# HGRN2 + GLA decoder layer: the samples' projections moved between the second steps' last outputs, a second value buffer, an earlier readout copy and a finer state wait

## What was changed

- TensorE: in steps with b = 1 (and a previous step), `pe_sample` x = 0 runs ahead of `pe_output` 2 and x = 1 ahead of `pe_output` 3; both ran behind `pe_a`. `pe_ga(4)` of step 1 goes with them.
- VectorE: `dve_raw` of the two goes ahead of `dve_og` 2 and 3. ScalarE: `act_ga(4)` goes ahead of square 2, the first activations of x = 0 ahead of `act_silu_r` 3.
- The HGRN values of the samples get a second buffer, in the space of `wga`, since the outer products that read the old values now come after the new values are written; it is cleared once in step 4.
- `dve_so` x = 1 (the readout's copy out of PSUM) runs ahead of the small key operations and of `keT` 0 and 1.
- `pe_output` waits for the first of the two state conversions of the previous step (SbA), and no longer for the second (SbL), which that output does not read.

```diff
--- before.py
+++ after.py
@@ -142,7 +142,12 @@
     Eb = [sb.alloc(f"Eb{h}", [128, 4, 128], F32) for h in range(3)]
     gaT = sb.alloc("gaT", [128, TT], BF16)
     wlr = sb.alloc("wlr", [128, 512], BF16)
+    wga_at = sb.cur
     wga = sb.alloc("wga", [128, 240], BF16)
+    after_wga = sb.cur
+    sb.cur = wga_at
+    s_v = [[s_v[0], sb.alloc("s_v0o", [128, 256], BF16)], [s_v[1]]]
+    assert sb.cur == after_wga
     keT = [sb.alloc(f"keT{h}", [128, 512], BF16) for h in range(3)]
     QE = [sb.alloc(f"QE{h}", [128, 4, 128], BF16) for h in range(3)]
     kd = [sb.alloc(f"kd{h}", [128, 4, 128], BF16) for h in range(3)]
@@ -611,19 +616,19 @@
             pe_fm(e, p, "Gr", 0)
             if group_at(i) is not None:
                 pe_outer(e, i - 2, 1)
+            if st.b == 1:
+                if st.p == 0:
+                    e.wait_ge(xs_dve.s, xs_dve.at("front"))
+                    pe_ga(e, 4)
+                pe_sample(e, st.p, 0)
             pe_output(e, p, 2)
             pe_fm(e, p, "Gr", 1)
+            if st.b == 1:
+                pe_sample(e, st.p, 1)
             pe_output(e, p, 3)
             if group_at(i) is not None:
                 pe_outer(e, i - 2, 0)
         pe_a(e, st)
-        if st.b == 1:
-            if st.p == 0:
-                e.wait_ge(xs_dve.s, xs_dve.at("front"))
-                pe_ga(e, 4)
-            pe_sample(e, st.p, 0)
-            pe_sample(e, st.p, 1)
-
         pe_v(e, st, "Hv", 0)
         if p is not None:
             pe_ssq(e, p, 0)
@@ -758,7 +763,7 @@
 
         x, h, j = (0, o, o) if o < 2 else (1, 2, o - 2)
         e.wait_ge(mask_dve.s, mask_dve.at(p.i, h))
-        e.wait_ge(conv_pool.s, conv_pool.at(p.i, h, 1))
+        e.wait_ge(conv_pool.s, conv_pool.at(p.i, h, 0))
 
         if o >= 2:
             e.wait_ge(og_dve.s, og_dve.at(p.i, o - 2))
@@ -829,13 +834,13 @@
             for j in range(2):
                 n = 2 * q + j
                 if x == 1:
-                    mm = e.matmul(bank[:, j * 256:(j + 1) * 256], lhsT=kmask[1][:, n, :], rhs=s_v[1][:], start=True,
+                    mm = e.matmul(bank[:, j * 256:(j + 1) * 256], lhsT=kmask[1][:, n, :], rhs=s_v[1][0][:], start=True,
                                   stop=True)
                 else:
                     for h in range(2):
                         hs = slice(h * 128, (h + 1) * 128)
                         mm = e.matmul(bank[:, j * 256 + h * 128:j * 256 + (h + 1) * 128], lhsT=kmask[0][:, n, hs],
-                                      rhs=s_v[0][:, hs], start=True, stop=True)
+                                      rhs=s_v[0][k // 4 % 2][:, hs], start=True, stop=True)
             mm.then_inc(smp_done.s, smp_done.up("out", k, x, q))
 
     def pe_readout(e, k, x):
@@ -971,13 +976,14 @@
         act_silu_q(e, st, 1)
         if p is not None:
             act_silu_r(e, p, 2)
+            if i == 1:
+                act_ga(e, 4)
             act_square(e, p, 2)
+            if st.b == 1:
+                act_sample_first(e, st.p, 0)
             act_silu_r(e, p, 3)
             act_square(e, p, 3)
         if st.b == 1:
-            if st.p == 0:
-                act_ga(e, 4)
-            act_sample_first(e, st.p, 0)
             act_sample_first(e, st.p, 1)
         if st.b == 2 and st.p > 0:
             act_sample_square(e, st.p - 1, 0)
@@ -1227,7 +1233,7 @@
         e.tensor_scalar(negb, negb, -1.0, None, op0=ALU.mult).then_inc(const_dve.s, const_dve.up("negb"))
         e.memset(gaT[:], 0.0).then_inc(const_dve.s, const_dve.up("gaT"))
         for x in range(2):
-            e.memset(s_v[x][:], 0.0).then_inc(const_dve.s, const_dve.up("sv", x))
+            e.memset(s_v[x][0][:], 0.0).then_inc(const_dve.s, const_dve.up("sv", x))
             e.memset(kmask[x][:], 0.0).then_inc(const_dve.s, const_dve.up("km", x))
         e.wait_ge(const_pool.s, const_pool.at("ident"))
         e.tensor_copy(ident_b[:], ident_f[:]).then_inc(const_dve.s, const_dve.up("identb"))
@@ -1255,31 +1261,35 @@
                 dve_sample_on(e, st.p - 1, 0)
             if gr is not None:
                 dve_update(e, i - 2, 1)
+            if st.b == 1:
+                dve_raw(e, st.p, 0)
             dve_og(e, p, 2)
             if st.b == 3 and st.p > 0:
                 dve_sample_on(e, st.p - 1, 1)
+            if st.b == 1:
+                dve_raw(e, st.p, 1)
             dve_og(e, p, 3)
         if gr is not None:
             dve_update(e, i - 2, 0)
-        if st.b == 1:
-            dve_raw(e, st.p, 0)
-            dve_raw(e, st.p, 1)
         dve_v(e, st, 0)
         dve_scan(e, st, 0)
         dve_v(e, st, 1)
         dve_scan(e, st, 1)
         dve_scan(e, st, 2)
+        if gr is not None:
+            dve_so(e, i - 2, 1)
         if st.b == 1:
             dve_small(e, st.p, 0)
             dve_small(e, st.p, 1)
+        if i == 4:
+            e.wait_ge(fill_done.s, fill_done.at("ga", 3))
+            e.memset(s_v[0][1][:], 0.0).then_inc(s_dve.s, s_dve.up("svo"))
         for h in range(2):
             e.wait_ge(gate_act.s, gate_act.at(i, h, "I"))
             if i > 0:
                 e.wait_ge(mm1_done.s, mm1_done.at(i - 1, h))
             e.scalar_tensor_tensor(keT[h][:], th[h][:], 1.0, g[h][:], op0=ALU.add,
                                    op1=ALU.mult).then_inc(ke_dve.s, ke_dve.up(i, h))
-        if gr is not None:
-            dve_so(e, i - 2, 1)
         e.wait_ge(fill_done.s, fill_done.at("Gq", i, 0))
         e.wait_ge(gate_act.s, gate_act.at(i, 2, "E"))
         if i > 0:
@@ -1352,8 +1362,10 @@
         e.wait_ge(smp_done.s, smp_done.at("p", p, x))
         if p == 0:
             e.wait_ge(const_dve.s, const_dve.at("sv", x))
+        elif p == 1 and x == 0:
+            e.wait_ge(s_dve.s, s_dve.at("svo"))
         e.tensor_copy(raw[:, 0:n], bank_of["smp", p, x][:, 0:n]).then_inc(s_dve.s, s_dve.up("raw", p, x))
-        e.tensor_copy(s_v[x][0:NS, :], bank_of["smp", p, x][0:NS, 256:512]).then_inc(s_dve.s, s_dve.up("v", p, x))
+        e.tensor_copy(s_v[x][p % (2 - x)][0:NS, :], bank_of["smp", p, x][0:NS, 256:512]).then_inc(s_dve.s, s_dve.up("v", p, x))
 
     def dve_small(e, p, x):
         raw, kb, qb = sraw[x][p % 2], s_kb[x], s_qb[x][p % 2]
```

## What the kernel has to compute

```python
def _mixer_layer(x, s_gla, s_hgrn, w_in, w_gate_lr, b_gate_lr, gla_norm_g, w_br_gla,
                 lb, hgrn_norm_g, w_br_hgrn, w_out, ln_g, ln_b):
    h = jnp.einsum('btd,de->bte', x, w_in)
    gq, gk, gv, gr, ga, hq, hf, hi, hr, mg_a, mg_b = jnp.split(h, SPLIT_POINTS, axis=-1)
    ...
    log_alpha = log_sigmoid(einsum(ga, w_gate_lr) + b_gate_lr) / GLA_TAU
    o_a, s_gla_new = _chunk_gated_linear(q, k, v, log_alpha, s_gla)
    o_a = _head_rmsnorm(o_a, gla_norm_g) * jax.nn.silu(gr)
    p_a = o_a @ w_br_gla
    ...
    f = lbf + (1.0 - lbf) * jax.nn.sigmoid(hf32)
    kh = (1.0 - lbf) * jax.nn.sigmoid(-hf32)
    o_b, s_hgrn_new = _chunk_gated_linear(silu(hq), kh, hi, log(f), s_hgrn)
    o_b = _head_rmsnorm(o_b, hgrn_norm_g) * jax.nn.silu(hr)
    p_b = o_b @ w_br_hgrn
    merged = jax.nn.sigmoid(mg_a) * p_a + jax.nn.sigmoid(mg_b) * p_b
    y = merged @ w_out
    # out = LayerNorm(ALPHA * x + y)
```

## Where the time went without the edit

| | us |
|---|---|
| time, median of 3 runs | 844.79 (844.47 to 846.25) |
| the profiled execution, its own time | 844.89 |
| its span, slowest core (the others 838.1 to 841.6) | 842.9 |
| TensorE matmul busy | 791.3 (94%) |
| VectorE busy | 483.4 (57%) |
| ScalarE busy | 429.6 (51%) |
| GpSimd busy | 411.1 (49%) |
| mean granted TensorE clock of this core | 0.988 |

### Profiler output for the unedited kernel

The page is one execution under the profiler, slowest core; times in us unless marked ns, Lnnn a source line. Parts: engine busy times, 40 slices in busy tenths (PEclk is TensorE's granted clock), DMA queues, the critical chain, the costliest instruction groups (busy, mean ns, idle before and its releaser), DMA issues.

```text
span 842.9 us, 18224 instructions; the slowest of 8 cores (838.1 to 842.9 us)
## 1 busy us (share of the span) xinstructions
PE 791.3 (94%) x5646; PEld 474.8 (56%) x5716; DVE 483.4 (57%) x917; ACT 429.6 (51%) x734; POOL 411.1 (49%) x430
## 2 busy tenths in 40 slices
PE   3988999999999999999999999989999999999991
PEld 0556656657666657656656656545555555554440
DVE  2445667677677768678768678632122112215998
ACT  1546567567567567577557567333111111114674
POOL 5233675672766673676663676461221222112554
PEclk9999999999999999999999999999999999999996
DMA  9947485534555635435731336852517221011763
GB/s 122 162 80 105 62 158 114 120 95 102 112 128 114 138 77 107 114 96 120 164 69 63 91 89 120 174 140 75 100 30 122 51 51 51 1 51 51 258 226 147
DMA packets 51964, 89.49 MB, mean 106 GB/s; under 512 B 29296, under 2 KB 34432, under 8 KB 50720
## 3 DMA queue, kind: packets, MB, share of 16 engines
q1 hardware_dynamic: 41872, 58.88, 25.3%
q0 software_dynamic: 10000, 29.45, 22.6%
HBM read 85.18 MB, written 26.28 MB: 132 GB/s over the span
## 4 chain that ended last, share of the span: by engine, by line
PE 83%; issue 4%; ACT 4%; DVE 4%; DMA 3%; POOL 1%; DVEq 0%; ACTq 0%; SPq 0%; POOLq 0%
PE PS L708 31%; PE PS L881 25%; PE PS L721 11%; PE PS L943 2%; DVE xtp L1469 2%; DMA wu<-wp 2%; PE PS L773 2%; PE PS L776 2%; PE PS L734 1%; ACT scr L1192 1%; PE PS L809 1%; DMA S<-s 1%; ACT g L989 1%; ACT xn L1205 1%; PE PS L811 1%
## 5 line engine op out<-in xcount | busy, mean ns | idle before, releaser
L708 PE MATMUL PS<-xT,wu 128*128 128x512 bf16 x908 | 214.8, 381 | 5.7 <-DMA wu<-wp 2.8
L708 PEld LDWEIGHTS PS<-xT,wu 128*128 128x128 bf16 x944 | 89.0, 98 | 96.0 <-issue 6.8
L465 POOL TENSOR_TENSOR mT<-m,thb 128x413 bf16<-128x413 f32 (+1 forms) x40 | 42.2, 1056 | 161.1 <-DVE thb L1436 161.1
L881 PE MATMUL PS<-xT,wu 128*128 128x413 bf16 (+1 forms) x640 | 118.9, 338 | 0.6 <-DVE so L1400 0.6
L881 PE MATMUL PS<-onT,wu 128*128 128x413 bf16 (+1 forms) x640 | 118.8, 338 | 0.0
L1430 DVE SCALAR_TENSOR_TENSOR m<-tha,PS 128x413 f32<-128x413 bf16 (+1 forms) x40 | 23.4, 585 | 135.4 <-PE PS L881 130.5
L536 POOL CAST S0b<-S 128x1024 bf16<-128x1024 f32 x32 | 34.2, 1067 | 126.4 <-DVE S L1392 66.2
L721 PE MATMUL PS<-wu,xT 128*128 128x256 bf16 x768 | 90.4, 274 | 3.1 <-ACT g L996 2.5
L881 PEld LDWEIGHTS PS<-xT,wu 128*128 128x128 bf16 x640 | 62.3, 98 | 49.8 <-issue 0.8
L881 PEld LDWEIGHTS PS<-onT,wu 128*128 128x128 bf16 x640 | 62.2, 98 | 48.8
L1160 ACT ACTIVATE tha<-PS 128x413 bf16<-128x413 f32 (+1 forms) x40 | 20.7, 516 | 134.6 <-PE PS L881 134.6
(11 more groups left out here) (158 smaller groups left out, 1271.1 us busy)
## 6 DMA issues: line engine op xcount, KB each, us to landing
S<-s SPq DMA_DIRECT2D x32, 512.0 KB, 6.4
s<-S SPq DMA_DIRECT2D x32, 512.0 KB, 4.1
wu<-wp POOLq DMA_DIRECT2D x20, 512.0 KB, 10.5
wu<-fw POOLq DMA_DIRECT2D x8, 1024.0 KB, 10.3
xtp<-xtok SPq DMA_DIRECT2D x16, 512.0 KB, 4.2
y<-xn SPq DMA_DIRECT2D x16, 512.0 KB, 2.9
onT<-wp POOLq DMA_DIRECT2D x7, 512.0 KB, 14.2
xT<-xb POOLq DMA_DIRECT2D x3, 1024.0 KB, 14.6
```

The source lines that it names most:

```text
L465: e.tensor_tensor(mT[:, dc, t0:t0 + n], m1[k % 2][:, 0:n], thb[k % 2][:, 0:n], op=ALU.add).then_inc(mt_pool.s, mt_pool.up(k))
L708: mm = e.matmul(bank[:], lhsT=wslot(st.p, piece)[:, col:col + 128], rhs=xT[:, c, X0 + st.t0:X0 + st.t0 + BLK], start=(c == 0), stop=(c == 7))
L881: mm = e.matmul(bank[:, 0:n], lhsT=wu[:, 2 * (dc % 3) + q // 2, w0:w0 + 128], rhs=rhs, start=(c == 0), stop=(c == 7))
```

## On the chip

The edit saved 0.86% of the run time.

| | before | after |
|---|---|---|
| time, median (4 runs each) | 845.52 us (844.47 to 846.57) | 838.24 us (837.22 to 839.16) |
| ratio, 95% interval | | 0.9914 (0.9894 to 0.9933) |
| span of the slowest core in the profile | 842.9 us | 836.5 us |
| mean of the eight cores' spans | 840.5 us | 833.5 us |

The kernel is faster by 7.3 us; 3.8 us were forecast.

What follows compares the result with a forecast made beforehand. TensorE was taken to bound every stage touched, so only its idle time and clock could give: 4.0 + 0.8 + 0.8 + 0.4 = 6.0 us at most, about 3.8 us kept, giving 841.0 us, range 837.8 to 844.6.

Steps and rivals of the forecast that it cites:

- the waits behind the bank of the decay logits: In second steps, TensorE's 2.5 us in step 1 and most of 1.8 us later should go: about 4.0 us.
- The finer state wait: TensorE's 2.0 us on SbL shorten by one conversion each of two times, about 0.8 us.
- The earlier readout copy: It should take about half of 1.7 us of TensorE's waits, 0.8 us.
- The clock: Step 1, granted 0.91 over 18 us: if lost idle time lowered it, up to 1.6 us return; 0.4 counted.
- the reduction from the sum of the terms: From 6.0 us at most to about 3.8: part returns as other waits, and the slowest core may have waited less.
- The way to a slower kernel: TensorE waits 1.5 us at the first sum of squares in four steps, only 2.5 us saved: 848 us; slower 0.07.

## Afterwards

### Why the time fell by 7.3 us where 3.8 were forecast

**The main cause.** In the second step of each group ScalarE stood still for the samples' raw projections before it read the bank of the decay logits, and TensorE's ring handed just that bank to one of its next fills. In step 1 that was a wait of 2.3 to 2.5 us, and on five of eight cores the clock fell right behind it. With only the samples' projections moved ahead of the last two outputs, and the state wait and the readout copy as they had been, the kernel took 840.2 us beside 846.0 us (ratio 0.9937, 0.9919 to 0.9955), so this move is 5.3 of the 7.3 us (3.8 to 6.9 by the interval). Step 1 alone went from 40.6 to 35.8 us in the mean of the cores, and with only step 1's samples put back in the changed kernel the wait of 2.3 to 2.5 us returned and that step took 38.6 us, or 40.1 and 40.3 us on the two cores whose clock fell.

**It is the bank, more than the overlap.** When only the one matmul of the decay logits went behind the samples' projections, with the projections where they had been and ScalarE waiting as before, the 2.3 us wait went too, the clock fell on no core, and step 1 took 37.1 us instead of 39.6 or 41.2. The Trainium skill, in "Perfetto Trace Analysis", section Optimizing Tensor Performance, has independent groups of matmuls rotate through PSUM banks so that reading one out overlaps the next. These traces agree, with a condition: six banks in turn did not hide one reader that came 2.3 to 2.5 us late, and they did hide it when its bank was handed on three fills later.

**The terms of the sum.** The forecast put the waits behind the bank of the decay logits at 4.0 us, and in the changed kernel the 2.5 and 1.8 us of them are gone. In the later second steps this held only thanks to the earlier readout copy, which the forecast took as separate: with the samples moved and the copy late, steps 5, 9 and 13 gained 0.2, 0.2 and 0.4 us, with both 0.6, 0.6 and 0.9 us.

**The finer state wait.** Forecast as one state conversion each off two waits, 0.8 us. Together with only the earlier copy, which does not run in step 1, it took 1.0 us off step 1 (39.6 to 38.6 us). On top of the samples' move it was worth 0.36 us (36.15 to 35.79 us), since that move by itself removes the second of the two waits, 0.76 us.

**The earlier readout copy.** Forecast at half of the 1.7 us that TensorE spent behind it. That was the wrong reading of the row: with the copy early the same three stalls, now 1.6 us, end on ScalarE's copy of the values, which came at nearly the same moment, and steps 5 and 9 did not get shorter. It helped in another place. With the samples moved but the copy late, the samples' keys in the second steps wait 0.3 us each for it, and steps 5, 9 and 13 take 34.41 us; with it early 33.98 us. So it is worth next to nothing alone and 1.3 us beside the samples' move, of which about 0.4 us return in later steps. That these 0.9 us are near the forecast's 0.8 us is luck: the stalls that were to shrink did not.

**The clock.** Forecast at 0.4 us of a possible 1.6. A core on which it fell needed 41.2 us for step 1, one on which it did not 39.6 us, so the price is 1.6 us; it fell on five of eight cores before and on none after, 1.0 us in the mean and all of 1.6 us on the core that was slowest before. Of this the forecast counted too little, although its row (0.91 over 18 us on that core) had the full price.

**The step that failed** is the reduction from the sum of the terms, 6.0 us "at most", to 3.8 us. The measured 7.3 us are above even the 6.0 us, mostly by the clock. The reduction supposed that part would return as new waits, because outputs 2 and 3 end closer to the sums of squares, and that the slowest core might be one that had waited less. Neither is in the traces: behind the change the sums of squares wait for nothing, as they did not in the other steps, where the same distance was there to be read, and the wait of step 1 stood on all eight cores (2.3 to 2.5 us), so every core gained. The way to a slower kernel, 1.5 us of wait at the square of output 3 in each second step, did not occur for the same reason. The measured 838.24 us lie only 0.4 us inside the lower end of the forecast's range (837.8 us), and the gain is about twice the likeliest one; the mean span fell by 7.0 us, of which step 1 gives 4.8 and steps 5, 9 and 13 give 2.1 us.

**What a stall costs beyond its listed wait.** Step 1 became 3.8 us shorter on a core whose clock had not fallen, and the waits that went from the list there are only 3.4 us (2.3 us, and 2.0 us down to 0.9 us). A listed wait begins where the last matmul is shown to end, but matmuls overlap in these traces, so the next could have started earlier. Core 7 before the change:

```profile
68.71 0.38 PE L787 MATMUL PS<-sqr,ones_h 128*128 128x512 bf16 x1
71.42 1.91 PE L721 MATMUL PS<-wu,xT 128*128 128x256 bf16 x16 [2.33 <-ACT g L996]
73.16 0.38 PE L787 MATMUL PS<-sqr,ones_h 128*128 128x512 bf16 x1
73.38 0.38 PE L784 MATMUL PS<-sqr,ones_h 128*128 128x512 bf16 x1
```

From start to start the stall takes 2.71 us, where without one the next 128x512 matmul starts 0.21 us behind the last: 2.50 us are lost, 0.17 us more than listed. Counted this way the three stalls of step 1 cost 2.50, 1.42 and 0.93 us before, and the one that is left costs 1.07 us. The difference, 3.78 us, is what step 1 lost on that core (39.55 to 35.79 us).

**What stays open.** Why the clock falls on some cores and not on others with the same wait was not settled. Nor was why moving only the matmul of the decay logits gave 3.0 us as a whole, although its four second steps are 4.5 us shorter in the mean of the cores.

### What to carry to other kernels

In a ring of buffers look at each wait's inherited bank, not only at the engine it names: issuing one cheap fill a few places later can hand the late bank to a fill that comes after it is free. When a wait ends on one releaser, ask which comes next before counting it as gained; here a copy that was named for 1.7 us was worth next to nothing alone, and 1.3 us once something else had moved. Read the price of a stall from start to start, and not from the listed wait: here it was 0.17 us more for each. Where a wait in a busy stretch is followed by a lower clock, add the full price of the fall for the core that sets the time.

### What the runs showed of the hardware

The clock fell in step 1 although no single wait there was longer than 2.5 us, and in these traces the more often the more TensorE had waited in that step. With 2.0 us of waits and then 2.3 to 2.5 us it fell on five of eight cores; with 0.9 us and then the same 2.3 to 2.5 us on three of sixteen (one in one kernel, two in another); with the 2.0 us alone, or 0.9 to 1.3 us alone, on none of thirty-two. These are single executions of each kernel, so the shares are rough. Core 3 of the kernel before, where it fell, and core 7, where it did not, with the same waits of 2.0 and 2.3 us (windows from 62 to 80 us; they begin step 1 at 38.8 and 41.6 us):

```profile
62.00:80.00 18.00, 15.68 (x135) 10.90 (x132) 10.55 (x17) 13.21 (x25) 5.40 (x7) 0.91 0.73 104
...
62.00:80.00 18.00, 15.67 (x197) 12.28 (x196) 10.67 (x18) 12.78 (x23) 3.70 (x5) 1.00 0.79 118
```

The first of them needed 41.2 us for step 1, the second 39.6 us. At the lower level a 128x512 matmul is shown with 0.63 us and the next starts 0.42 us later; at the upper one 0.38 and 0.21 us (73.16 and 73.38 us of core 7 above). The Trainium skill, in "TensorE: Matmul & The Clock Gate", section What's actually happening, has the gate set the clock by how busy TensorE has been, between 1.2 and 2.4 GHz; the two spacings, a factor of two, agree.
